# Gate stage of a two-layer encoder: rings of six one-hot buffers, five U blocks as fp32, and the first query in halves

## What was changed

- The query weights and keys of the first two heads go to other buffers and are loaded before the store of x. The first query is computed in two halves of 128 tokens, each when its half of h is there.
- The one-hot rings have six buffers instead of four, and the makers run four batches ahead instead of two.
- Blocks 51 to 55 are not split. Each is multiplied as plain fp32, in eight pieces of one 128-row step, one piece after a batch, in four batches of five.
- The fp32 product needs an unsplit h that lives through the gate stage. It is copied, 1 MB, into a V buffer that block 47 used last; the load of block 50 and all later ones are issued after that copy.

```diff
+RING = BATCHES + 2
+RAW = AHEAD - FREE_AHEAD
+HOT_AHEAD = 4
+SPLIT = PK - RAW
+        hot1 += [act_w[...], hot2.pop()]
+        hot2.pop()
+        spare = u_hl[1][...]
+        hot2 += [spare[:, b * HOT * PK:(b + 1) * HOT * PK]... for b in range(BATCHES)]
+        h_raw = v_hl[1][...].bitcast(F32).rearrange("p (k t) -> p k t", k=DC)
-        wq_slot = b_f.rearrange("p (s k n) -> p s k n", s=2, k=DC)
+        wq_slot = [f.rearrange("p (k n) -> p k n", k=DC) for f in (attn_f, slots)]
+        key_slot = v_sb
...
+                for s in range(2):
+                    sp.wait_ge(s_mixn, 4 * l + 2 * s + 2)
+                    load_head(s, s)
                 sp.wait_ge(s_x1, TT * (l + 1))
                 sp.dma_start(x_d.ap(), xs_f).then_inc(s_spill, 16)
...
-                for c in range(EARLY, EARLY + AHEAD):
-                    sp.wait_ge(s_u_lo, l * PK + c - (3 if c < EARLY + 2 else 1))
+                for c in range(EARLY, EARLY + FREE_AHEAD + 2):
+                    sp.wait_ge(s_u_lo, l * SPLIT + c - (3 if c < EARLY + 2 else 1))
                     load_u(l, c, c % 2)
+                    if c == EARLY + 1:
+                        sp.wait_ge(s_u_mm, 2 + l * PK + EARLY)
+                        sp.dma_start(h_raw, hT).then_inc(s_hraw, 16)
+                for c in range(EARLY + FREE_AHEAD + 2, EARLY + AHEAD):
+                    sp.wait_ge(s_u_mm, 2 + l * PK + c - 1)
+                    load_u(l, c, c % 2)
...
-                keep_busy(4, 3)
+                def first_query(a):
+                    pe.wait_ge(s_hT, (2 * l + 1) * 4 + 2 * a + 2)
+                    pe.wait_ge(s_wq[0], 32 * (l * (PH // 2) + 1))
+                    for k in range(DC):
+                        m = pe.matmul(ps[:, 1, a * P:(a + 1) * P], wq_slot[0][:, k, :], hT[:, k, a * P:(a + 1) * P], ...)
+                    if a:
+                        m.then_inc(s_q, 1)
+                first_query(0)
+                keep_busy(2, 3)
...
+                def raw_chunk(n):
+                    j, k = divmod(n, DC)
+                    j += FREE_AHEAD
+                    if k == 0:
+                        pe.wait_ge(s_u_ld[j % 2], 16 * (l * U_LD + EARLY_LD + j // 2 + 1))
+                        if j == FREE_AHEAD:
+                            pe.wait_ge(s_hraw, 16 * (l + 1))
+                    m = pe.matmul(ps[:, AHEAD_BANK[j], o:o + S], u_raw[j % 2][:, k, :], h_raw[:, k, :],
+                                  start=(k == 0), stop=(k == DC - 1))
+                    if k == DC - 1:
+                        m.then_inc(s_u_mm, 1)
...
-                    if t % GAP_AHEAD == GAP_AHEAD - 3 and ahead < AHEAD:
-                        up_ahead(EARLY + ahead, ahead, early_hl[ahead % 4])
-                        ahead += 1
+                    if t % 5 < 4 and chunk < RAW * DC:
+                        raw_chunk(chunk)
+                        chunk += 1
...
-                high_ahead(3)
...
-                    if t in split:
-                        high_ahead(split[t])
+                    if t == 0:
+                        act.wait_ge(s_hraw, 16 * (l + 1))
...
-                    if t in low_after:
-                        low_ahead(low_after[t])
```

More of the change, by code:

```diff
@@ L64 @@
 FREE_AHEAD = 3
-GAP_AHEAD = 10
+RAW = AHEAD - FREE_AHEAD
+HOT_AHEAD = 4
+SPLIT = PK - RAW
 V_LD = EARLY_LD + (PK - EARLY) // 2
@@ L117, in encoder @@
             v_hl[i][:, :, :].rearrange("p r (k n) -> p r k n", k=DC) for i in range(2)]
+        hot1 += [act_w[:, :, :].rearrange("p r t -> p (r t)").rearrange("p (j n) -> p j n", j=HOT), hot2.pop()]
+        hot2.pop()
+        spare = u_hl[1][:, :, :, :].rearrange("p r k n -> p (r k n)")
+        hot2 += [spare[:, b * HOT * PK:(b + 1) * HOT * PK].rearrange("p (j n) -> p j n", j=HOT) for b in range(BATCHES)]
         iota_ps_cols = slice(S, S + PK)
+        h_raw = v_hl[1][:, :, :].rearrange("p r n -> p (r n)").bitcast(F32).rearrange("p (k t) -> p k t", k=DC)
         early_raw = [u_raw[i][:, :, :].rearrange("p k n -> p (k n)") for i in range(2)] + v_raw
@@ L185, in encoder @@
         mixn = hT_f.rearrange("p (a n) -> p a n", a=TT)
-        wq_slot = b_f.rearrange("p (s k n) -> p s k n", s=2, k=DC)
+        wq_slot = [f.rearrange("p (k n) -> p k n", k=DC) for f in (attn_f, slots)]
+        key_slot = v_sb
         at[0] = big
         assert big + DC * D + TT * D >= EARLY * S
-        key_slot = take(2 * P).rearrange("p (s n) -> p s n", s=2)
         def again(words):
@@ L333, in encoder @@
         s_u_mm = sem("s_u_mm")
+        s_hraw = sem("s_hraw")
         s_v_mm = sem("s_v_mm")
@@ L444, in layer @@
                     first_u(k)
-                sp.wait_ge(s_x1, TT * (l + 1))
-                sp.dma_start(x_d.ap(), xs_f).then_inc(s_spill, 16)
                 def load_head(h, s):
                     ih = l * PH + h
-                    sp.dma_start(wq_slot[:, s, :, :], w_query[bass.ds(ih, 1), :, :]
+                    sp.dma_start(wq_slot[s], w_query[bass.ds(ih, 1), :, :]
                                  .rearrange("o p n -> (o p) n").rearrange("p (k n) -> p k n", k=DC))\
@@ L455, in load_head @@
                                  .rearrange("o p n -> (o p) n")).then_inc(s_wq[s], 16)
+                for s in range(2):
+                    sp.wait_ge(s_mixn, 4 * l + 2 * s + 2)
+                    load_head(s, s)
+                sp.wait_ge(s_x1, TT * (l + 1))
+                sp.dma_start(x_d.ap(), xs_f).then_inc(s_spill, 16)
                 def next_u(c, s):
-                    sp.wait_ge(s_u_lo, l * PK + c - 1)
+                    sp.wait_ge(s_u_lo, l * SPLIT + c - RAW - 1)
                     load_u(l, c, s)
@@ L479, in head_loads @@
                         c = h * HEAD_UPS + j + 4
-                        sp.wait_ge(s_u_lo, l * PK + c - 3)
+                        sp.wait_ge(s_u_lo, l * SPLIT + c - 3)
                         early_u(c, (s * HEAD_UPS + j) % 4)
-                for s in range(2):
-                    load_head(s, s)
                 with sp.Fori(0, PH // 2 - 1) as hp:
@@ L489, in layer @@
                 head_loads(PH - 1, 1, False, HEAD_UPS - 4)
-                for c in range(EARLY, EARLY + AHEAD):
-                    sp.wait_ge(s_u_lo, l * PK + c - (3 if c < EARLY + 2 else 1))
+                for c in range(EARLY, EARLY + FREE_AHEAD + 2):
[6 more added lines that the diff above has]
+                    sp.wait_ge(s_u_mm, 2 + l * PK + c - 1)
                     load_u(l, c, c % 2)
                 for s in range(2):
-                    sp.wait_ge(s_u_lo, l * PK + EARLY + AHEAD - 1 + s)
+                    sp.wait_ge(s_u_mm, 2 + l * PK + EARLY + AHEAD - 1 + s)
                     early_v(s, s)
@@ L800, in _ @@
                 w_out_half(1, 1, 1)
-                keep_busy(4, 3)
+                def first_query(a):
+                    pe.wait_ge(s_hT, (2 * l + 1) * 4 + 2 * a + 2)
+                    pe.wait_ge(s_wq[0], 32 * (l * (PH // 2) + 1))
+                    for k in range(DC):
+                        m = pe.matmul(ps[:, 1, a * P:(a + 1) * P], wq_slot[0][:, k, :], hT[:, k, a * P:(a + 1) * P],
+                                      start=(k == 0), stop=(k == DC - 1))
[3 more added lines that the diff above has]
+                keep_busy(2, 3)
                 pe.wait_ge(s_xn, 4 * l + 4)
@@ L805, in up @@
                 def up(c, hl, bank, o):
-                    n = l * PK + c
-                    pe.wait_ge(s_u_lo, n + 1)
+                    pe.wait_ge(s_u_lo, l * SPLIT + c + 1)
                     terms = ((0, 0), (0, 1), (1, 0))
@@ L816, in up_wide @@
                 def up_wide(c, hl, bank):
-                    pe.wait_ge(s_u_lo, l * PK + c + 1)
+                    pe.wait_ge(s_u_lo, l * SPLIT + c - RAW + 1)
                     both = ps[:, bank, :].rearrange("p (r t) -> p r t", r=2)
@@ L835, in up_early @@
                     up(c, early_hl[k], 4 + k % 2, 0)
+                def raw_chunk(n):
[5 more added lines that the diff above has]
+                            pe.wait_ge(s_hraw, 16 * (l + 1))
+                        if j == 4:
+                            pe.wait_ge(s_gelu, 2 + l * PK + EARLY)
+                    o = AHEAD_HALF[j] * S
+                    m = pe.matmul(ps[:, AHEAD_BANK[j], o:o + S], u_raw[j % 2][:, k, :], h_raw[:, k, :],
+                                  start=(k == 0), stop=(k == DC - 1))
+                    if k == DC - 1:
+                        m.then_inc(s_u_mm, 1)
                 def up_ahead(c, j, hl):
@@ L858, in query @@
                     for k in range(DC):
-                        m = pe.matmul(ps[:, 6, 0:S], wq_slot[:, s, k, :], hT[:, k, :],
+                        m = pe.matmul(ps[:, 6, 0:S], wq_slot[s][:, k, :], hT[:, k, :],
                                       start=(k == 0), stop=(k == DC - 1))
@@ L881, in head @@
                             head_scores(h + 1, 1 - s)
-                pe.wait_ge(s_hT, (2 * l + 2) * 4)
-                query(0, 0, 0)
+                first_query(1)
```

(82 more changed lines are left out.)

## What the kernel has to compute

```python
def _peer(h, w_query, sub_keys, expert_u, expert_v):
    q = (h @ w_query).reshape(bsz, seq, 8, 128)
    s1 = einsum('bshk,hnk->bshn', q[..., :64], sub_keys[0])
    s2 = einsum('bshk,hnk->bshn', q[..., 64:], sub_keys[1])
    t1, i1 = top_k(s1, 16); t2, i2 = top_k(s2, 16)
    top_s, top_c = top_k((t1[..., :, None] + t2[..., None, :]).reshape(bsz, seq, 8, 256), 16)
    experts = e1 * 128 + e2              # e1, e2: the keys behind top_c
    gates = softmax(top_s)
    act = gelu(einsum('td,ted->te', h, expert_u[experts]))
    return einsum('te,ted->td', gates * act, expert_v[experts])
```

## Baseline

| What | Value |
|---|---|
| median of three runs | 2116.72 us |
| profiled execution | 2114.93 us, span 2113.1 us, granted clock 0.99 |
| PE busy | 2013.9 us (95%) |
| DVE busy | 1594.4 us (75%) |
| ACT busy | 1025.4 us (49%) |
| POOL busy | 694.4 us (33%) |
| layer 1, last output product to first up (204 to 224 us) | first query at 216.43 us, first up at 223.55 us |
| layer 1, gate stage | selection ready 399.88 us, first batch 402.56 us, last batch ends 494.4 us |
| same, 400 to 420 us | PE 16.78, DVE 18.47, ACT 18.43, POOL 13.72 us busy |

### Its profile

One profiled execution on the slowest core, in us unless ns is written; L12 is line 12 of the kernel. 1 busy time (PEld: TensorE's weight loads), 2 busy tenths in 40 slices (PEclk: granted clock), 3 DMA queues, 4 the chain that ended last, 5 costly groups with the idle time before them and its releaser, 6 DMA issues.

```text
span 2113.1 us, 37179 instructions
## 1 busy us (share of the span) xinstructions
PE 2013.9 (95%) x11526; PEld 1675.6 (79%) x11526; DVE 1594.4 (75%) x3065; ACT 1025.4 (49%) x1737; POOL 694.4 (33%) x537
## 2 busy tenths in 40 slices
PE   6999999988999999999989999998899999999997
PEld 5764899887887888888867559998878788888886
DVE  6992677787779977777779738778867788777775
ACT  3543454695345444444444425548943544444443
POOL 6992566772000400000059817666700012000000
PEclk9999999999999999999999999999999999999998
DMA  5223554203558555555422235442055665555553
GB/s 193 94 71 125 180 182 160 100 22 123 194 198 292 186 192 189 189 189 189 140 91 100 90 134 194 163 157 71 11 179 193 206 219 180 194 186 193 184 193 110
DMA packets 90973, 330.42 MB, mean 156 GB/s; under 512 B 10452, under 2 KB 14676, under 8 KB 88573
## 3 DMA queue, kind: packets, MB, share of 16 engines
q1 hardware_dynamic: 90860, 329.23, 46.0%
q10 hardware_dynamic: 16, 0.02, 0.0%
HBM read 326.04 MB, written 3.16 MB: 156 GB/s over the span
## 4 chain that ended last, share of the span: by engine, by line
PE 75%; POOL 7%; issue 7%; DVE 5%; DVEq 2%; ACT 2%; DMA 1%; POOLq 1%; ACTq 0%; SPq 0%
PE ps L849 31%; PE ps L812 14%; PE ps L822 12%; PE ps L826 5%; PE ps L859 3%; POOL arena L1805 3%; POOL v_raw L1805 3%; PE ps L776 3%; PE ps L610 2%; DVE arena L1315 2%; POOL u_raw L1805 1%; PE ps L645 1%; PE ps L728 1%; DVE arena L1485 1%; PE ps L605 1%
## 5 line engine op out<-in xcount | busy, mean ns | idle before, releaser
L849 PE MATMUL ps<-v_hl,w_hl 128*128 128x512 f32 x3072 | 731.6, 392 | 14.7 <-DVE v_hl L1315 14.6
L849 PEld LDWEIGHTS ps<-v_hl,w_hl 128*128 128x128 f32 x3072 | 575.8, 189 | 142.1 <-DVE v_hl L1315 20.9
L822 PE MATMUL ps<-h_hl,u_hl 128*128 128x512 f32 x1152 | 418.3, 397 | 0.0
L1805 POOL TENSOR_TENSOR arena<-arena 128x256 f32<-128x256 f32 (+1 forms) x225 | 213.8, 983 | 371.3 <-DVE arena L1315 368.3
L1315 DVE TENSOR_TENSOR v_hl<-v_raw,v_hl 128x1024 fp32r<-128x1024 f32 x208 | 258.5, 1243 | 45.9 <-ACT v_hl L1141 42.0
L826 PE MATMUL ps<-h_hl,u_hl 128*128 128x256 f32 x1008 | 282.6, 280 | 0.0
L1141 ACT ACTIVATE v_hl<-v_raw 128x1024 fp32r<-128x1024 f32 x208 | 218.9, 1053 | 112.1 <-PE ps L849 96.6
L1315 DVE TENSOR_TENSOR u_hl<-u_raw,u_hl 128x1024 fp32r<-128x1024 f32 x148 | 187.0, 1263 | 114.2 <-ACT u_hl L1103 113.3
L822 PEld LDWEIGHTS ps<-h_hl,u_hl 128*128 128x128 f32 x1152 | 216.4, 188 | 45.1
L1103 ACT ACTIVATE u_hl<-u_raw 128x1024 fp32r<-128x1024 f32 x144 | 152.4, 1058 | 135.0 <-PE ps L822 134.7
L1250 ACT ACTIVATE act_w<-act_w 128x256 f32<-128x256 f32 x144 | 60.1, 417 | 301.5 <-DVE act_w L1750 301.5
(11 more groups left out here) (181 smaller groups left out, 2895.7 us busy)
## 6 DMA issues: line engine op xcount, KB each, us to landing
u_raw<-in_expert_u SPq DMA_DIRECT2D x208, 512.0 KB, 3.3
v_raw<-in_expert_v SPq DMA_DIRECT2D x208, 512.0 KB, 3.3
v_raw<-in_expert_u SPq DMA_DIRECT2D x48, 512.0 KB, 4.2
u_raw<-in_expert_v SPq DMA_DIRECT2D x48, 512.0 KB, 3.3
arena<-in_w_in SPq DMA_DIRECT2D x16, 512.0 KB, 3.8
arena<-in_w_in SPq DMA_DIRECT2D x8, 1024.0 KB, 5.1
arena<-in_ssm_b SPq DMA_DIRECT2D x16, 512.0 KB, 4.3
arena<-in_w_out SPq DMA_DIRECT2D x4, 2048.0 KB, 9.5
```

The lines of the kernel that those rows point to most:

```text
L822: return pe.matmul(both, hl[:, 0, k, :], h_hl[:, :, k, :], start=(k == 0), stop=(k == DC - 1))
L849: m = pe.matmul(ps[:, 2 * a + half, :], w_hl[s][:, wp, a * P:(a + 1) * P], v_hl[s][:, vp, half * 512:(half + 1) * 512], start=(first and j ...
L1805: return pool.tensor_tensor(o, a, b, op)
```

## Expected

The prediction took TensorE to set the time in most of the program, with the change acting at three places per layer where it waits; 2 x (-5.2 - 6 + 5.6) = -11 us gave 2106 us, range 2096 to 2118.

## Timing with the edit

The edit hardly moved the run time (-0.45%).

The changed kernel takes 2106.74 us (median of five, 2103.32 to 2110.58) against 2115.94 us for the kernel before (median of five, 2112.98 to 2118.91): ratio 0.9955, 95% interval 0.994 to 0.997, 9.2 us less. The forecast was 2106 us.

A forecast was written before the change was run, and what follows sets the result against it.

The forecast's parts named there:

- The query: First query of each layer: weights early and half done beside the norm, first up near 218.3 us, about 5.2 us saved per layer.
- The copy of h: Before the selection: the copy waits for block 47, block 50 loads behind it, selection near 405.5 us, 5.6 us lost per layer.
- the one from block 50 to the selection: End of the mixing part: block 50 comes at about 398.9 us, ScalarE holds last gelu and softmax, selection near 405.5.
- The gate stage: From the selection to the last copy, 94.8 us before: ScalarE alone bounds it after the change, 6 us saved per layer.
- without splits and whole ups: Gate stage: with both gone, ScalarE alone bounds it, at 89.4 us by its rows or 86 by its pace.
- The 2.5 us that the forecast read for each whole up: Gate stage before the change: each up in it was said to stop the batches for about 2.5 us.
- the one by its pace, 86 us: Gate stage: ScalarE's bound of 86 us, from the 2.68 us that a pair of batches takes near the end.
- The other, 89.4 us: Gate stage: ScalarE's bound by its rows, squares 39.3 us, Relus twice 11.6 and copies 26.9, together 89.4 us.
- The sum: Both layers: query -5.2, gate stage -6 and copy of h +5.6 us per layer, twice, giving -11 us.

## Review

### Why the prediction was right, and where it was wrong

**What decided the time.** The first query did; the two other effects, a shorter gate stage and a late copy of h, cancel. Before, the query's weights and keys were loaded behind the 1 MB store of x in the same queue, and all 256 tokens were multiplied after h was complete; now the weights come ahead of the store, and only the second half of the query (2.05 us) is left. From the last output product to the first up TensorE needs 12.18 us instead of 18.05 in layer 1 and instead of 18.22 in layer 2, 11.9 us together. Some 2 us of each layer's 5.9 are the wait for the weights (h at 214.45 us, query at 216.43 before), some 3.9 the half of the query that is done earlier (5.99 us before, 2.05 now). Put alone into the kernel before, this part gave 2105.85 us (2114.19 before), about as much as the whole change with its 2106.74 (2115.94 before).

**The query, right in mechanism, a little small.** 5.2 us per layer were forecast, 5.9 and 6.0 came. The forecast put the first up at 218.3 us, and it came at 217.84; the half that is left took 2.05 us, near the low end of the 1.9 to 3 us forecast.

**The copy of h, right in mechanism, too small.** A copy of h that waits for block 47 was to hold back the load of block 50, and with it the selection (the picks of all tokens, ready for the one-hots): 5.6 us per layer were forecast, 6.98 were lost in layer 1. The queue stands until block 47 is multiplied (copy issued at 386.69 us), then issues the copy, and only then the load of block 50; ScalarE gets that block at 393.78 us and holds the last gelu and the softmax of the gates until then. TensorE waits 6.09 us for the transposes of the selection, and from their start to the selection pass 2.65 us instead of 1.91. With the copy moved one load back, the selection came 176.33 us after the first up, as before the change, where the changed kernel needs 183.31, and the time fell to 2091.82 us. Counted from the first up, the wait for the copy moved the issue of block 50's load by 5.3 us (169.4 against 164.1 us after it), and the load, behind 1 MB in its queue, then took 6.48 us instead of about 3.2. The Trainium skill's page "DMA: Bandwidth & Descriptors", section "Queues, rings and completion order", says that each DMA engine takes the descriptors of a ring in order. The trace is in line with that: those 6.48 us are nearly twice the 3.4 us that are the median for such loads; no run tells such an order apart from a mere sharing of the engines.

The step of the forecast that was too short is the one from block 50 to the selection: it had 398.9 and 405.5 us, 6.6 us apart, where the kernel before took 8.26 (391.62 to 399.88); with those the loss would have been 7.3 us.

**The gate stage, right in size, with one half of its reason shown.** 6 us per layer were forecast and 6.92 came, in layer 1 from the selection to the first product with V (97.73 us before, 90.81 now). The forecast put the gain down to two things together, "without splits and whole ups". For the whole ups this is shown: with blocks 51 to 55 unsplit, but each multiplied whole after one batch in ten, the stretch was 97.52 us, and the time 2119.62 us (2115.33 before). A block of 3.46 us on TensorE stops the gates for 1.28 us, five times a layer, and eight pieces of 0.43 us between the batches don't. The 2.5 us that the forecast read for each whole up off the waits are not its price; 6.92 us for five are 1.4 us each, with the splits in it.

For the splits it stays open: their removal gave nothing net while the blocks stood whole, but each of these fp32 blocks is 0.59 us longer than the three products it replaces, which can hide up to 2.95 us per layer (an estimate). With the pieces spread, the chain of waits runs over ScalarE, 2.68 us for a pair of batches, as forecast, and four splits of 1.05 us put back there would lengthen it by up to 4.2 us (an estimate from ScalarE's rows before the change); no run tries it.

Of the forecast's two bounds for ScalarE the one by its pace, 86 us, was the better: from the selection to the end of the last copy pass 88.14 us now, 95.34 before. The other, 89.4 us, adds rows that overlap; from 402 to 494.5 us ScalarE was busy for 84.05 us before, its four splits included. The deeper rings have no part in the gain: with four buffers and two batches ahead the stretch was 90.50 us, with six and four 90.81.

**The sum, close to the measurement partly by luck.** 5.2 + 6 - 5.6 gave 11 us for two layers; the three stretches measured give 5.87 + 6.92 - 6.98 in layer 1, and 11.8 us in the program: two gains that were larger than forecast and a loss that was, too. The medians differ by 9.2 only. The two profiled executions are 4.39 us apart at the store of the result, so in them 7.4 of the 11.8 us are lost outside these stretches: 4.09 us in the mixing part of layer 2, 1.82 and 1.35 in the V stages of the two layers, and 0.16 ahead of them. The forecast had no term for this. The stretch windows of the kernel before (us, engines busy, granted clock, DMA), the mixing part of layer 2 and the first 20 us with V of layer 1:

```profile
1059.07:1246.20 187.13, 177.37 (x997) 116.24 (x997) 137.19 (x246) 81.40 (x162) 128.03 (x130) 0.99 0.29 102
497.61:517.61 20.00, 20.00 (x81) 16.29 (x82) 12.79 (x21) 6.37 (x6) 0.00 (x0) 0.92 0.54 183
```

The same windows of the changed kernel:

```profile
1055.24:1246.46 191.22, 181.82 (x996) 118.84 (x997) 137.20 (x246) 81.28 (x162) 127.97 (x130) 0.96 0.30 106
491.96:511.96 20.00, 20.00 (x76) 16.15 (x77) 11.84 (x20) 5.89 (x6) 0.00 (x0) 0.85 0.51 167
```

The same 997 products or so take 4.09 us more at a mean granted clock of 0.96 than at 0.99, and the first products with V run at 0.85 instead of 0.92. These are means over its two levels, 2.4 GHz (1.0) and 1.2 GHz; in the mixing part of the changed kernel, for one, 16 products (L662) take 3.63 us at the lower level, right after TensorE waited 2.52 us for GpSimd, and 1.92 us elsewhere. The kernel with the early query alone, without pieces and copy, has the same in its profiled execution (190.05 us for the mixing part, clock 0.98, and 0.86 at the start of the V stage), so neither the rings nor the pieces are needed for it. Nor does the early query bring it every time, though its weights are now loaded inside the mixing part: the kernel with the early query, the copy and whole fp32 blocks took 187.01 us for that part at 0.99, as the kernel before. The five times of the changed kernel lie 7 us apart. Why the lower level of the clock comes in one execution and not in another, and whether the early query makes it more frequent, stays open.

**What wasn't separated.** Splits spread as finely as the fp32 pieces weren't tried; whether unsplit blocks are needed at all for the short gate stage is open. So is the share of the earlier load and of the halves of the query, which were changed together; the 2 and 3.9 us above are read from the traces.

### What to carry to other kernels

An early transfer that waits for a buffer delays every later transfer of its queue: a queue is an in-order program too, so place a waiting copy behind the loads that someone needs first. Moving this one copy by one load was worth 14.0 us in the traces' two layers (2106.74 against 2091.82 us in medians, whose kernels before took 2115.94 and 2114.19). Long blocks of filler work on a busy engine stop a pipeline that runs beside them (1.28 us for each block of 3.46); the same work in pieces of 0.43 us left the pace of 2.68 us for a pair of batches as it was. And when three terms of several microseconds sum to a forecast that fits, measure each of them: here two of the three cancelled.

### What the runs showed that was not expected

- Deeper rings did nothing: 90.50 us for the gate stage with four buffers, 90.81 with six, although the chain of waits runs over GpSimd's scaling with four and over ScalarE with six.
- Plain fp32 costs TensorE 0.43 us for 128 x 128 x 256 (3.46 us for eight), and one fp32r product of that size 0.12 us (2.87 us for 24 in the kernel before), 3.6 times as much. The Trainium skill's page "FP8 and Floating Point Precision", section "TensorE Precision Notes", counts four passes for true fp32; the trace comes near that. An unsplit block thus costs TensorE 0.59 us more than three fp32r products of parts, and in pieces between the batches it still let the gate stage become 6.92 us shorter.
- A wait of 6.09 us left TensorE at a mean granted clock of 0.73 from 399 to 405 us in the changed kernel, partly at 1.2 GHz, where the 24 products of block 50 took 4.20 us instead of 3.11.
